# Reordering the indexer stream, the taps and the search's paced work, and moving q's gain into an eviction, in a one-core decoder step

## The chip, the core and the metric

The kernel runs on one core of one Trainium2 chip. The metric is the device time of one execution in microseconds (us). Each run of three gave one time; their median is used. The profile is one execution recorded by the hardware profiler.

## The reference, cut to what matters

One inference step of a hybrid decoder layer: 1024 prompt rows and 8 sample rows, model width 1024, all in float32. The parts that the change touches are these:

```python
z = rms_norm(x, norm_g) @ w_in                    # q k v gate_a qi ki wi glu_a glu_b gate_c
q = rms_norm(zq per head of 64) * q_g             # k likewise with k_g
score[t, s] = sum_h w[t, h] * relu(qi[t, h] . ki[s] / 8)    # 8 index heads of 64
idx = top_k(causal score, 256)                    # per prompt row, and per sample row over 8192 cached keys
out = softmax(q . k[idx] / 8 + bias) @ v[idx]
conv = silu(layer_norm(depthwise_conv(glu, width 31)))      # 512 channels
y = x + concat(out * silu(gate_a), conv * silu(gate_c)) @ w_out
```

For the prompt the selected keys are not gathered: the 256th largest score of each row is found bit by bit, and a mask is made from it. For the 8 sample rows the positions of the selected keys are computed, and their cached keys and values are fetched.

## The kernel before, in words

Every engine's instructions are written out by hand in program order, and each waits on semaphores; nothing is reordered by a planner. One block per engine: TensorE (PE), ScalarE (ACT), VectorE (DVE), GpSimd (POOL) and SyncE (SP, which issues the plain DMAs). PSUM has eight banks, b0 to b7; `begin(tag, unit)` makes PE wait until the bank's last content has been drained. A float32 matmul shows as two PE instructions.

**The convolution's taps.** `taps` (L1319) does 31 taps for each of four groups of 128 channels on DVE, one `scalar_tensor_tensor` of 128x1024 each, into an accumulator `ctmp`. Each tap waits for the one just before it. Between the taps stand small pieces of the sample's work; one of them (L1373) waits for a matmul that `own_score` (L658) issues on PE behind the first v projection.

**The stream.** The cached index keys come in 8 turns. POOL fetches four tiles `cin` of 128x1024, `cached_turn(n)` (L1306) transposes them on DVE into `ct`, `cached(n)` (L684) multiplies each of the four on PE in a 32-column tile of its own (into b6) and then does `weigh(n-1)` (L678, into b7), ACT applies relu (`cached_out`, L1101) and stores the weighted scores to the buffers `sc16a` and `sc16b` (`scores_out`, L1094), from where SP writes them to DRAM. Alongside, the prompt's index scores are computed in 40 chunks: `CHUNKS` (L439) lists (i, hp, a), where i is the block of 128 rows (2 to 7), hp a pair of heads and a the column start; a chunk is at most 512 columns wide. `index_scores(n)` (L702) does both heads e of a chunk as two concurrent 64-row tiles into b2/b3 or b4/b5 by turns, `index_relu` (L1114) evicts each to one of four `relu` tiles, and `weighted` (L1379) adds each, times its weight, to the score rows `sc(i)` on DVE. Each `weighted` waits for the one just before it. The v projections (`natural`, L574, eight steps of contraction each) lie between. The loop over nine slots (L715 on PE, L1142 on ACT, L1394 on DVE) sets the order: v of tile s, half of the slot's chunks between its fourth and fifth step, a cached turn, the other half, a second turn. In slots 5 to 7 DVE does a turn before the half of chunks that stands on PE ahead of that turn. `sc16b` lies in the space of block 7's score rows, so the first `weighted` of block 7 waits until the last of it is in DRAM (L1382).

**The search.** DVE and ACT count in 32 rounds how many scores of each row reach a candidate; `group_sum` (L559) adds up the sample's counts with one matmul on PE per round, 34 in all. PE does projections meanwhile: the rest of v, 12 pieces each of gate a and gate c, and the first `K_EARLY` (L491) tiles of k. `pace` (L568) puts the sums among them: one every `COLUMNS_PER_SUM` (L500) columns of moving data, which is the total divided by 35.

**The norms.** A loop over `NORMED`, k tiles 0 to 8 and q tiles 7 to 0 and 8 (the ninth is the sample's rows), projects, squares on ACT (L1204), normalises on DVE (`norm`, L1578: a scaling L1594, then the gain L1598), transposes on PE (`norm_transpose`, L769) and evicts on ACT (`norm_out`, L1170, with the factor -1/8 for q). Into it are threaded the sample's selection (`equal_before` L743, `chosen` L1509, `chosen_before` L748, `ranks` L1519), the masks of the six score blocks, and 16 rank matmuls: `rank_row(s)` (L753) multiplies in a 32-row tile into b6 or b7 by turns, `positions` (L1530) reduces the result on DVE. Four of them follow the projection and the transpose in each of steps 5 to 8. Attention and the output projection come behind.

Of the kernel before, what the change touches and what calls it, by code (L numbers as in the profile page):

```python
# [5 lines left out]
F32 = mybir.dt.float32  # L6
# [4 lines left out]
ALU = mybir.AluOpType  # L11
# [130 lines left out]
def build(nc, offs, x_prompt, x_sample, cache_k, cache_v, cache_ki, state_conv, page_table, rel_bias, norm_g,  # L142
# [73 lines left out]
    sc16 = [sb("sc16a", [16, 32, 2, 16], F32, rKV), sb("sc16b", [16, 32, 2, 16], F32, rSC + 12800)]  # L216
# [66 lines left out]
    gqB = sb("gqB", [P, 2, HD], F32)  # L283
    ss = sb("ss", [P, 16], F32)
# [80 lines left out]
    zn_ready = sem("zn_ready")  # L365
    zn_out = [sem(f"zn_out{i}") for i in range(2)]
# [79 lines left out]
    FIRST_SLOT, SLOTS = 5, NT + 1  # L446
    CACHED_AT = {1: (0,), 4: (1,), 5: (2, 3), 6: (4, 5), 7: (6, 7)}

    def chunks_in(s):

        last = sum(1 for x in CHUNKS if x[0] < NT - 1)
        if s == SLOTS - 1:
            return range(last, len(CHUNKS))
        k, n = s - FIRST_SLOT, SLOTS - 1 - FIRST_SLOT
        return range(max(k, 0) * last // n, max(k + 1, 0) * last // n)

    def cached_in(s):

        return CACHED_AT.get(s, ())

    def halves(s):

        c = chunks_in(s)
        return c[:len(c) // 2], c[len(c) // 2:]
# [11 lines left out]
    NTAP = len(DVE_CHUNKS) * CW  # L476

# [13 lines left out]
    K_EARLY = 4  # L491
# [23 lines left out]
    def _(pe):  # L515
# [199 lines left out]
        for s in range(SLOTS):  # L715
            one, two = halves(s)

            def between():
                for n in one:
                    index_scores(n)  # L720

            if s < NT:
                natural("v", s, 2, between)
            else:
                between()
            if s == 0:
                own_score()
            for n in cached_in(s)[:1]:
                cached(n)
            for n in two:  # L730
                index_scores(n)
            for n in cached_in(s)[1:]:
                cached(n)
# [35 lines left out]
        def norm_transpose(n):  # L769
            g, t = NORMED[n]  # L770
            if t == NT:
                return
            wait(zn_ready, n + 1)
# [129 lines left out]
        def query_rows(n):  # L903

            r = (n - K_FROM) // 2
            if 0 <= r < 16 and r % 2 == 0:
                b = r // 2
                wait(zn_ready, len(NORMED))
# [106 lines left out]
    def _(act):  # L1015
# [98 lines left out]
        def index_relu(n):  # L1114

            for e in range(2):
                tag = ("ix", n, e)
                u = 2 * n + e
# [5 lines left out]
        def evacuate(g, m):  # L1124
# [12 lines left out]
            if g == "gc":  # L1137
                a, n = piece_rows(m)
                piece_out(g, m, gcT[:, m // 3, a:a + n], sT[:, 3], ACT.Silu)


        for s in range(SLOTS):  # L1142
            one, two = halves(s)
            for n in one:
                index_relu(n)
            if s < NT:
                evacuate("v", s)
            for n in cached_in(s)[:1]:
                cached_out(n)
            for n in two:  # L1150
                index_relu(n)
            for n in cached_in(s)[1:]:
                cached_out(n)
# [16 lines left out]
        def norm_out(n):  # L1170
            g, t = NORMED[n]
            if t < NT:
# [86 lines left out]
    def _(v):  # L1259
# [32 lines left out]

        v.wait_ge(pt_in, 32)
# [25 lines left out]
        def taps(lo, hi):  # L1319
            for m in range(lo, hi):  # L1320
                c, j = DVE_CHUNKS[m // CW], m % CW
# [4 lines left out]
                if j == 0:  # L1326
                    v.wait_ge(u_done, 3 * c + 3)
                src = uT[:, c, j:j + SEQ]
                acc_ = ctmp[:, m // CW % 2, :]
                if j == 0:  # L1330
                    ins = vec.tensor_scalar(acc_, src, chw[:, c, 0:1], chw[:, c, CW:CW + 1], ALU.mult, ALU.add)
                else:
                    v.wait_ge(taps_done, m)
# [45 lines left out]
        def weighted(n):  # L1379
# [4 lines left out]
            for e in range(2):  # L1384
                u, h = 2 * n + e, 2 * hp + e
                src, dst = relu[:, u % 4, 0:width(n)], sc(i)[:, a:a + width(n)]
                v.wait_ge(*plan.drained(("ix", n, e)))
                if h == 0:
                    vec.tensor_scalar(dst, src, wI[:, i, 0:1], None, ALU.mult).then_inc(relu_used, 1)
                else:  # L1390
                    v.wait_ge(relu_used, u)
                    vec.scalar_tensor_tensor(dst, src, wI[:, i, h:h + 1], dst, ALU.mult, ALU.add).then_inc(relu_used, 1)  # L1392

        for s in range(FIRST_SLOT, SLOTS):  # L1394
            one, two = halves(s)
            for n in cached_in(s)[:1]:
                cached_turn(n)
            for n in one:
                weighted(n)
            for n in cached_in(s)[1:]:  # L1400
                cached_turn(n)
            for n in two:
                weighted(n)

# [173 lines left out]
        def norm(n):  # L1578
# [15 lines left out]
            vec.tensor_tensor(o, z, nrs[0:r, :].unsqueeze(2).broadcast_to([r, H, HD]), ALU.mult).then_inc(plan.drain_sem(("z", g, t)), 1)  # L1594
            v.wait_ge(*plan.drained(("z", g, t)))
# [63 lines left out]
        def decode_piece(n):  # L1659
            if n == 11:  # L1660

                v.wait_ge(zs_in, 16 * 2)
                v.wait_ge(zn_ready, len(NORMED))
# [174 lines left out]
    def _(g):  # L1838
# [54 lines left out]
        g.wait_ge(zn_ready, len(NORMED))  # L1893
# [18 lines left out]
    def _(sp):  # L1912
# [35 lines left out]
        load_w(1)  # L1948
        sp.dma_start(rb0[:, :], rel_bias[0:1, :].broadcast_to([NB, H])).then_inc(own_bias_in, 16)
# [117 lines left out]
```

## Time and profile before

| | |
|---|---|
| median of three runs | 1021.0 us (1017.45 to 1022.96) |
| the profiled execution | 1022.88 us |
| its span, first to last instruction | 1021.0 us |
| busy: PE, DVE, ACT, POOL | 918.9, 690.4, 348.6, 84.4 us |
| mean granted TensorE clock | 0.947 of full speed |

The span falls into stages: loading and normalising x (to 33 us), projections with the convolution's taps beside them (to 264 us), the stream (264 to 364 us), the search (364 to 507 us), the norms and the sample's selection (507 to 698 us), attention (698 to 943 us) and the rest of the output projection. Times in rows are microseconds from the span's start. A row of the timeline merges neighbouring instructions of one group: start, length, engine, line, operation, tiles, shapes, count, and in brackets the idle time before it and what ended it.

### The profile page before, as it was taken

How to read it: one execution, taken by the hardware profiler on the slowest of the kernel's cores; microseconds unless marked ns; L12 is line 12 of the kernel's file. 1: busy time of each engine (PE TensorE's matmuls, PEld its weight loads, DVE VectorE, ACT ScalarE, POOL GpSimd, SP SyncE). 2: the span in 40 equal slices, each digit the busy share in tenths (PEclk: the TensorE clock that was granted, in tenths of full speed). 3: DMA queues.
4: the chain of work that ended last, by engine and by line, in shares of the span. 5: the costliest groups of instructions: out<-in, count | busy, mean ns of one | idle time of the engine just before them, and what ended most of it. 6: DMA issues, size and time to landing. Idle time of an engine off the chain costs nothing.

```text
span 1021.0 us, 11394 instructions
## 1 busy us (share of the span) xinstructions
PE 918.9 (90%) x3952; PEld 508.5 (50%) x3952; DVE 690.4 (68%) x1532; ACT 348.6 (34%) x750; POOL 84.4 (8%) x89
## 2 busy tenths in 40 slices
PE   3999999999988679999969898797697889999998
PEld 2866666664332236666534244453465555445432
DVE  4218999998587788888898888956587564332101
ACT  6311101101344568888600000313855363321000
POOL 0120112001133000000000000001011010310000
PEclk9899999999999979999989799798799799999999
DMA  8272011213255050020030000005021111321111
GB/s 298 92 206 27 1 47 39 84 47 119 83 167 168 16 177 30 1 83 1 0 103 32 11 31 1 1 1 214 21 64 52 32 35 39 124 83 41 64 63 43
DMA packets 35459, 69.90 MB, mean 68 GB/s; under 512 B 9625, under 2 KB 12097, under 8 KB 35393
## 3 DMA queue, kind: packets, MB, share of 16 engines
q1 hardware_dynamic: 28233, 43.99, 13.3%
q0 software_dynamic: 7168, 25.17, 7.6%
q8 instruction: 32, 0.52, 0.2%
q14 instruction: 26, 0.21, 0.1%
HBM read 58.52 MB, written 11.11 MB: 68 GB/s over the span
## 4 chain that ended last, share of the span: by engine, by line
PE 78%; DVE 13%; ACT 3%; issue 3%; DMA 1%; SPq 1%; DVEq 0%; POOL 0%; ACTq 0%; POOLq 0%
PE ps L529 74%; PE ps L532 5%; DVE SC L1392 2%; DVE ct L1314 1%; DMA xn<-in_x_prompt 1%; DVE pv L1570 1%; ACT PTs L1018 1%; DVE eqm L1420 1%; ACT uT L1191 1%; DVE LB L1571 1%; DVE uT L1776 0%; ACT relu L1122 0%; ACT sqj L1031 0%; DVE junk L1420 0%; DVE zN L1594 0%
## 5 line engine op out<-in xcount | busy, mean ns | idle before, releaser
L529 PE MATMUL ps<-xT,W 128*128 128x344 f32 x960 | 286.9, 457 | 0.0
L529 PEld LDWEIGHTS ps<-xT,W 128*128 128x128 f32 x960 | 180.9, 191 | 90.8 <-issue 3.5
L529 PE MATMUL ps<-W,xT 128*128 128x512 f32 (+3 forms) x576 | 224.8, 546 | 0.0
L1340 DVE SCALAR_TENSOR_TENSOR ctmp<-uT,chw,ctmp 128x1024 f32<-128x1024 f32 x116 | 153.0, 1319 | 4.0
L529 PEld LDWEIGHTS ps<-W,xT 128*128 128x128 f32 (+1 forms) x576 | 95.8, 188 | 114.4 <-issue 113.8
L1159 ACT ACTIVATE sgj<-SC,cand,sense 128x1024 bf16<-128x1024 f32 (+2 forms) x96 | 104.4, 1088 | 25.8 <-DVE cand L1474 20.8
L1018 ACT ACTIVATE PTs<-ps 128x512 f32<-128x512 f32 (+3 forms) x96 | 43.0, 483 | 128.2 <-PE ps L532 123.5
L1807 DVE TENSOR_TENSOR ps<-ps,TP 128x256 f32<-128x256 f32 (+1 forms) x64 | 26.4, 412 | 69.4 <-PE ps L529 69.0
L1204 ACT ACTIVATE nsq<-ps 128x512 f32<-128x512 f32 (+1 forms) x18 | 10.7, 596 | 163.2 <-DVE nss L1583 115.8
L532 PE MATMUL ps<-Cc,Pm 128*128 128x128 f32 x288 | 47.3, 304 | 17.6 <-ACT PTs L1018 17.0
L529 PE MATMUL ps<-W,uT 128*128 128x512 f32 x128 | 60.1, 613 | 0.0
L529 PE MATMUL ps<-W,qT 128*128 128x512 f32 x128 | 58.8, 601 | 0.0
L1812 DVE CUSTOM_DVE_ANT_0 Pm<-ps,SC 128x1024 f32<-128x1024 f32 (+7 forms) x64 | 48.5, 758 | 9.9 <-PE ps L532 7.9
L532 PEld LDWEIGHTS ps<-Cc,Pm 128*128 128x128 f32 x288 | 34.6, 154 | 40.8 <-issue 39.0
L1420 DVE TENSOR_SCALAR_CACHE_REDUCE junk<-SC,cand 128x768 bf16<-128x768 f32 (+2 forms) x67 | 54.6, 815 | 0.0
L1787 DVE TENSOR_TENSOR resid<-resid,ps 128x512 f32<-128x512 f32 (+1 forms) x18 | 12.3, 684 | 60.8 <-PE ps L529 60.8
L1218 ACT ACTIVATE Pm<-Pm,mn 128x1024 f32<-128x1024 f32 (+7 forms) x64 | 49.5, 774 | 9.4 <-DVE mn L1812 8.8
L1885 POOL DMA_INDIRECT KVr<-in_cache_k,idx x16 | 16.0, 1000 | 438.3 <-DVE zq L1598 336.9
L529 PE MATMUL ps<-kiT,qiT 64*128 64x512 f32 (+3 forms) x160 | 37.0, 570 | 15.6 <-ACT relu L1122 15.1
L1392 DVE SCALAR_TENSOR_TENSOR SC<-relu,wI,SC 128x512 f32<-128x512 f32 (+3 forms) x70 | 45.9, 656 | 7.6 <-ACT relu L1122 0.8
L1852 POOL DMA_INDIRECT cin<-in_cache_k_idx,pidx x32 | 34.5, 1079 | 179.6 <-DVE ct L1314 141.9
L1122 ACT ACTIVATE relu<-ps 128x512 f32<-128x512 f32 (+3 forms) x80 | 38.5, 524 | 31.4 <-PE ps L529 16.7
(309 smaller groups left out, 1007.6 us busy)
## 6 DMA issues: line engine op xcount, KB each, us to landing
W<-in_w_in SPq DMA_DIRECT2D x8, 2048.0 KB, 8.9
xn<-in_x_prompt SPq DMA_DIRECT2D x8, 512.0 KB, 7.7
W<-in_w_out SPq DMA_DIRECT2D x1, 4096.0 KB, 13.7
resid<-in_x_prompt SPq DMA_DIRECT2D x16, 256.0 KB
out<-resid SPq DMA_DIRECT2D x16, 256.0 KB
out<-V SPq DMA_DIRECT2D x8, 256.0 KB
out<-zN SPq DMA_DIRECT2D x8, 256.0 KB, 2.0
bias_rows<-tprow SPq DMA_DIRECT2D x1, 1536.0 KB
```

What stands on the lines that cost most here:

```text
L529: return nc.tensor.matmul(out, lhsT, rhs, start=start, stop=stop)
L532: return nc.tensor.transpose(out, in_, ident[0:n, 0:n])
L1018: nc.scalar.activation(out, in_, func, scale=scale).then_inc(plan.drain_sem(tag), 1)
L1122: nc.scalar.activation(relu[:, u % 4, 0:width(n)], pt(tag)[:, 0:width(n)], ACT.Relu, scale=HD ** -0.5).then_inc(plan.drain_sem(tag), 1)
L1159: last = nc.scalar.activation(sgj[:, j, 0:s.shape[1]], s, ACT.Sign, bias=cand[:, j:j + 1].bitcast(F32), scale=sense[:, j:j + 1], accum_out ...
L1218: nc.scalar.activation(Pm[:, n % 3, 0:L], Pm[:, n % 3, 0:L], ACT.Exp, bias=mn[:, n % 4:n % 4 + 1], scale=-1.0, accum_out=sums[:, n:n + 1]) ...
L1340: ins = vec.scalar_tensor_tensor(conv[:, c, :] if j == CW - 1 else acc_, src, chw[:, c, j:j + 1], acc_, ALU.mult, ALU.add)
L1392: vec.scalar_tensor_tensor(dst, src, wI[:, i, h:h + 1], dst, ALU.mult, ALU.add).then_inc(relu_used, 1)
L1420: last = vec.tensor_scalar((eqm, junk)[q % 2][:, 0:s.shape[1]], s, against(j), 0.0, op, ALU.add, accum_out=cnt[:, j:j + 1] if j < 6 else c ...
L1807: link(vec.tensor_tensor(s[:, L - bw:L], s[:, L - bw:L], TP[:, h, BAND - bw:BAND], ALU.subtract))
L1812: vec.tensor_tensor_reduce(out=Pm[:, n % 3, 0:L], in0=s, in1=m, scale=1.0, scalar=3.0e38, op0=ALU.add, op1=ALU.min, accum_out=mn[:, n % 4: ...
L1852: pool.indirect_dma_start(out=cin[:, ch % 4, :], out_offset=None, in_=pages_ap, in_offset=bass.IndirectOffsetOnAxis(ap=pidx[:, ch % 8, ch ...
```

## The change

- **Stream.** v tiles 0 to 4 and cached turns 0 and 1 come first. Then PE does two chunks, cached turn 2, half of v5, six chunks with the next turn behind the sixth, the other half of v5, six more chunks and a turn, and so on to v7. On DVE turn 2+j stands ahead of chunk 6j, on PE behind chunk 6j+1. For blocks 4 to 7 the two chunks of a head pair are evicted and added by turns, and a `weighted` waits only for the last one on the same columns. `sc16b` moves to the space of `gcT`.
- **Taps.** 19 taps of the first channel group alone, then taps of neighbouring groups by turns, and 19 of the last alone; a tap waits for its own group's last.
- **Rounds.** `K_EARLY` goes from 4 to 2.
- **Rank matmuls.** In twos: both banks are awaited first; the first two of four stand between the halves of the projection.
- **q's gain.** For the prompt's q, DVE no longer multiplies by the gain; it is loaded per partition (`qgc`), scaled once, and used as the eviction's scale.

```diff
-    FIRST_SLOT, SLOTS = 5, NT + 1
-    CACHED_AT = {1: (0,), 4: (1,), 5: (2, 3), 6: (4, 5), 7: (6, 7)}
...
+    V_AHEAD = 5
+    def sums_order():
+        order, n = [], 0
+        while n < len(CHUNKS):
+            two = CHUNKS[n][0] >= 4
+            order += [(n, 0), (n + 1, 0), (n, 1), (n + 1, 1)] if two else [(n, 0), (n, 1)]
+            n += 2 if two else 1
+        return order
+    SUMS = sums_order()
+    TURN_AT = {2 + 6 * j: 2 + j for j in range(6)}
+    TURN_BEFORE = {6 * j: 2 + j for j in range(6)}
...
+    ALONE = 19
+    def tap_order():
+        order, at_ = [(0, j) for j in range(ALONE)], [ALONE, 0, 0, 0]
+        for c in range(3):
+            while at_[c] < CW:
+                order += [(c, at_[c]), (c + 1, at_[c + 1])]
+                at_[c] += 1
+                at_[c + 1] += 1
+        return order + [(3, j) for j in range(at_[3], CW)]
...
-    K_EARLY = 4
+    K_EARLY = 2
...
+        for t in range(V_AHEAD):
+            natural("v", t, 2)
+            if t == 0:
+                own_score()
+            if t == 1:
+                cached(0)
+        cached(1)
+        def stream(lo, hi):
+            for n in range(lo, hi):
+                index_scores(n)
+                if n + 1 in TURN_AT:
+                    cached(TURN_AT[n + 1])
+        done = [0]
+        def half_turn():
+            stream(done[0], done[0] + 6)
+            done[0] += 6
+        stream(0, 2)
+        done[0] = 2
+        for t in range(V_AHEAD, NT):
+            natural("v", t, 2, half_turn)
+            half_turn()
+        stream(done[0], len(CHUNKS))
...
-        def rank_row(s):
+        def rank_rows(one, two):
             wait(made["rank_selectors"], 1)
-            b, tl = RANKED[s]
-            r = 32 * (b // 2)
-            o = begin(("gr", s), f"b{6 + s % 2}")
-            mm(o[:, :], OH[r:r + 32, b % 2, tl * P:(tl + 1) * P], dM[r:r + 32, 0:SEG]).then_inc(plan.fill_sem(("gr", s)), 1)
+            for s in (one, two):
+                begin(("gr", s), f"b{6 + s % 2}")
+            for s in (one, two):
+                b, tl = RANKED[s]
+                r = 32 * (b // 2)
+                mm(pt(("gr", s)), OH[r:r + 32, b % 2, tl * P:(tl + 1) * P], dM[r:r + 32, 0:SEG]).then_inc(plan.fill_sem(("gr", s)), 1)
...
         for n, (g, t) in enumerate(NORMED):
+            s0 = 4 * (n - 5)
             if n >= K_EARLY:
-                natural(g, t)
+                natural(g, t, between=(lambda: rank_rows(s0, s0 + 1)) if 5 <= n <= 8 else None)
...
             if 5 <= n <= 8:
-                for s in range(4 * (n - 5), 4 * (n - 4)):
-                    rank_row(s)
+                rank_rows(s0 + 2, s0 + 3)
...
+                if g == "q":
+                    act.wait_ge(q_weight, 1)
                 copy(dst[:, :, t * P:(t + 1) * P], pt(("tr", g, t)).rearrange("p (c n) -> p c n", c=4), ("tr", g, t),
-                     scale=1.0 if g == "k" else -HD ** -0.5)
+                     scale=1.0 if g == "k" else qgc[:, 0:1])
...
+        v.wait_ge(q_weight_in, 32)
+        vec.tensor_scalar(qgc[:], qgc[:], -HD ** -0.5, None, ALU.mult).then_inc(q_weight, 1)
         v.wait_ge(pt_in, 32)
...
-            if (i, hp, a) == (NT - 1, 0, 0):
-                v.wait_ge(scd_out[1], 128)
...
+        for n in range(len(CHUNKS)):
+            if n in TURN_BEFORE:
+                cached_turn(TURN_BEFORE[n])
+            if n % 2 == 0:
+                for u in range(2 * n, 2 * n + 4):
+                    weighted(u)
...
+            if g == "q" and t < NT:
+                return
             v.wait_ge(*plan.drained(("z", g, t)))
...
         load_w(1)
+        for half in range(2):
+            sp.dma_start(qgc[64 * half:64 * half + 64, :], qg[0:1, :].rearrange("a d -> d a"), allow_slow_non_contiguous=True).then_inc(q_weight_in, 16)
```

ACT's order follows PE's: it evicts the four score tiles of a pair of chunks, then the cached turn behind them, then v5, v6 and v7 behind chunks 7, 19 and 31.

## Rows read from the trace of the kernel before

**Rows 1.** The page's part 4, the chain that ended last, by engine.
```profile
PE 78%; DVE 13%; ACT 3%; issue 3%; DMA 1%; SPq 1%; DVEq 0%; POOL 0%; ACTq 0%; POOLq 0%
```

**Rows 2.** Busy time of two stretches: us, PE, PEld, DVE, ACT, POOL, clock, DMA, GB/s.
```profile
270.00:311.00 41.00, 33.68 (x150) 12.25 (x150) 33.46 (x47) 20.70 (x47) 14.18 (x13) 1.00 0.51 161
...
312.00:316.00 4.00, 4.00 (x21) 0.90 (x18) 3.48 (x6) 1.19 (x2) 0.00 (x0) 0.57 0.68 240
```

**Rows 3.** Waits from 186 to 364 us: who for whom, us, times, longest.
```profile
DVE ct L1314 <- PE ps L529: 13.7, 4, 6.1
...
DVE SC L1389 <- DMA decode_scores<-sc16b: 5.6, 1, 5.6
```

**Rows 4.** Timeline of the stream on DVE: turn 2, turn 7, the search's start.
```profile
263.69 4.62 DVE L1314 STREAM_TRANSPOSE ct<-cin 128x1024 f32<-128x1024 f32 x4 [6.10 <-PE ps L529]
...
330.57 4.62 DVE L1314 STREAM_TRANSPOSE ct<-cin 128x1024 f32<-128x1024 f32 x4 [2.75 <-PE ps L529]
...
363.51 0.06 DVE L1448 MEMSET sense<- 128x4 f32 x1 [0.60 <-POOL SC L1880]
```

**Rows 5.** Timeline of the stream on PE and ACT, 261 to 281 us.
```profile
261.68 1.95 PE L529 MATMUL ps<-ct,Qb 128*32 128x512 f32 x16
...
263.42 1.02 PE L529 MATMUL ps<-drelu,Wb 128*16 128x512 f32 x2
...
264.37 3.70 PE L529 MATMUL ps<-W,xT 128*128 128x512 f32 x8
...
268.00 1.56 PE L529 MATMUL ps<-kiT,qiT 64*128 64x384 f32 x8
...
271.89 1.13 PE L529 MATMUL ps<-kiT,qiT 64*128 64x512 f32 x4 [0.25 <-ACT relu L1122]
...
273.02 1.16 ACT L1122 ACTIVATE relu<-ps 128x512 f32<-128x512 f32 x2 [0.39 <-PE ps L529]
...
279.28 1.99 PE L529 MATMUL ps<-kiT,qiT 64*128 64x512 f32 x8
```

**Rows 6.** The page's part 5, the additions to the score rows.
```profile
L1392 DVE SCALAR_TENSOR_TENSOR SC<-relu,wI,SC 128x512 f32<-128x512 f32 (+3 forms) x70 | 45.9, 656 | 7.6 <-ACT relu L1122 0.8
```

**Rows 7.** Timeline of DVE among the taps.
```profile
81.16 39.86 DVE L1340 SCALAR_TENSOR_TENSOR ctmp<-uT,chw,ctmp 128x1024 f32<-128x1024 f32 x29
121.06 1.28 DVE L1340 SCALAR_TENSOR_TENSOR uT<-uT,chw,ctmp 128x1024 f32<-128x1024 f32 x1
122.26 0.81 DVE L1331 TENSOR_SCALAR ctmp<-uT,chw 128x1024 f32<-128x1024 f32 x1
...
232.05 0.16 DVE L1374 TENSOR_TENSOR SD<-ps,Cc 128x1 f32<-128x1 f32 x1 [3.84 <-PE ps L529]
```

**Rows 8.** Timeline of the search on DVE: its first and last of 32 candidates.
```profile
368.38 0.17 DVE L1464 TENSOR_SCALAR cand<-cand 128x7 uint32<-128x7 uint32 x1
...
504.71 0.17 DVE L1474 SCALAR_TENSOR_TENSOR cand<-tk,candx 128x7 uint32<-128x7 uint32 x1
```

**Rows 9.** The search's wait for the group sum, by line: busy, mean ns, idle before.
```profile
L1470 DVE SCALAR_TENSOR_TENSOR tk<-ps,sgn 128x1 uint32<-128x1 f32 x31 | 4.9, 158 | 15.6 <-PE ps L529 15.5
```

**Rows 10.** Timeline behind the search: the last paced projections, the sample's first wait.
```profile
516.21 9.67 PE L529 MATMUL ps<-W,xT 128*128 128x512 f32 x18
...
528.49 0.15 DVE L1511 TENSOR_TENSOR dsc<-cnt,ps 128x1 f32<-128x1 f32 x1
```

**Rows 11.** Timeline of one group of four rank matmuls, step 7.
```profile
578.76 0.75 DVE L1536 TENSOR_SCALAR_CACHE_REDUCE pv<-ps,Cc 128x512 f32<-128x512 f32 x1 [0.74 <-PE ps L529]
...
579.58 2.00 PE L529 MATMUL ps<-dM,OH 32*128 32x512 f32 x4 [0.92 <-DVE pv L1536]
```

**Rows 12.** Timeline of q's first norm, and of attention's first scores.
```profile
643.58 0.69 DVE L1598 TENSOR_TENSOR zN<-zN,gqB 128x512 f32<-128x512 f32 x1
...
644.32 1.12 PE L532 MATMUL ps<-Cc,zN 128*128 128x128 f32 x4 [9.12 <-DVE zN L1598]
...
698.69 1.99 PE L529 MATMUL ps<-kT,qT 64*128 64x512 f32 x8 [2.49 <-DVE zN L1594]
```

More of the change, by code:

```diff
@@ L215, in build @@
     relu = sb("relu", [P, 4, 512], F32, rTP)
-    sc16 = [sb("sc16a", [16, 32, 2, 16], F32, rKV), sb("sc16b", [16, 32, 2, 16], F32, rSC + 12800)]
+    sc16 = [sb("sc16a", [16, 32, 2, 16], F32, rKV), sb("sc16b", [16, 32, 2, 16], F32, rGC)]
     uT = sb("uT", [P, 4, CW - 1 + SEQ], F32, rU)
@@ L365, in build @@
     zn_ready = sem("zn_ready")
+    q_weight = sem("q_weight")
+    q_weight_in = sem("q_weight_in")
     zn_out = [sem(f"zn_out{i}") for i in range(2)]
@@ L444, in width @@
         return min(512, (i + 1) * P - a)
-    FIRST_SLOT, SLOTS = 5, NT + 1
-    CACHED_AT = {1: (0,), 4: (1,), 5: (2, 3), 6: (4, 5), 7: (6, 7)}
[L449 to L464, printed above, removed]
+    V_AHEAD = 5
[9 more added lines that the diff above has]
+    TURN_BEFORE = {6 * j: 2 + j for j in range(6)}
     EVACUATED_EARLY = NT
@@ L713, in index_scores @@
                 mm(pt(("ix", n, e))[:, 0:width(n)], qiT[r, hp, i * P:(i + 1) * P], kiT[r, a:a + width(n)]).then_inc(plan.fill_sem(("ix", n, e)), 1)
[L715 to L726, printed above, removed]
-                own_score()
-            for n in cached_in(s)[:1]:
-                cached(n)
-            for n in two:
-                index_scores(n)
-            for n in cached_in(s)[1:]:
-                cached(n)
+        for t in range(V_AHEAD):
+            natural("v", t, 2)
+            if t == 0:
+                own_score()
+            if t == 1:
[3 more added lines that the diff above has]
+            for n in range(lo, hi):
+                index_scores(n)
+                if n + 1 in TURN_AT:
[10 more added lines that the diff above has]
+        stream(done[0], len(CHUNKS))
         for g, m in STAGE_UNITS:
@@ L772, in norm_transpose @@
                 return
-            wait(zn_ready, n + 1)
+            if g == "k":
+                wait(zn_ready, n + 1)
+            else:
+                wait(*plan.drained(("z", g, t)))
             o = begin(("tr", g, t), f"b{4 + n % 2}")
@@ L907, in query_rows @@
                 b = r // 2
-                wait(zn_ready, len(NORMED))
+                wait(zn_ready, NT + 2)
                 o = begin(("qb", b), "b7")
@@ L1112, in cached_out, with index_relu @@
                 scores_out(7)
-        def index_relu(n):
-            for e in range(2):
+        def index_relu(lo, hi):
+            for u in range(lo, hi):
+                n, e = SUMS[u]
                 tag = ("ix", n, e)
-                u = 2 * n + e
                 act.wait_ge(*plan.full(tag))
@@ L1138, in evacuate @@
                 a, n = piece_rows(m)
+                if m == 0:
+                    act.wait_ge(scd_out[1], 128)
                 piece_out(g, m, gcT[:, m // 3, a:a + n], sT[:, 3], ACT.Silu)
[L1142 to L1153, printed above, removed]
+        for t in range(V_AHEAD):
+            evacuate("v", t)
+            if t == 1:
+                cached_out(0)
+        cached_out(1)
+        for n in range(len(CHUNKS)):
+            if n % 2:
+                index_relu(2 * n - 2, 2 * n + 2)
+            if n + 1 in TURN_AT:
+                cached_out(TURN_AT[n + 1])
+            t = V_AHEAD + (n - 7) // 12
+            if n % 12 == 7 and t < NT:
+                evacuate("v", t)
         ev = EVACUATED_EARLY
@@ L1377, in _, with weighted @@
         taps(NTAP - 8, NTAP)
-        def weighted(n):
+        def weighted(u):
+            n, e = SUMS[u]
             i, hp, a = CHUNKS[n]
-            if (i, hp, a) == (NT - 1, 0, 0):
-                v.wait_ge(scd_out[1], 128)
[L1384 to L1403, printed above, removed]
+            h = 2 * hp + e
+            src, dst = relu[:, u % 4, 0:width(n)], sc(i)[:, a:a + width(n)]
+            v.wait_ge(*plan.drained(("ix", n, e)))
+            if h == 0:
+                vec.tensor_scalar(dst, src, wI[:, i, 0:1], None, ALU.mult).then_inc(relu_used, 1)
+                return
+            for w in range(u):
+                if CHUNKS[SUMS[w][0]][0::2] == (i, a):
+                    last = w
+            v.wait_ge(relu_used, last + 1)
+            vec.scalar_tensor_tensor(dst, src, wI[:, i, h:h + 1], dst, ALU.mult, ALU.add).then_inc(relu_used, 1)
+        for n in range(len(CHUNKS)):
+            if n in TURN_BEFORE:
[3 more added lines that the diff above has]
+                    weighted(u)
         rows = [sc(i) for i in ACT_BLOCKS + DVE_BLOCKS] + [SD[:, :]]
```

15 lines of the change are left out of this document (10 added, 5 removed).

## The prediction

> **What bounds the kernel now.** I read the chain that ended last first: three quarters of it are TensorE (PE), 13% VectorE (DVE) [rows 1]. That is an average over stages, so the second view is the busy time of a stretch. In the stream no engine is full: from 270 to 311 us PE and DVE are each busy some 33 of 41 us, and ACT half [rows 2]. There they hand tiles to each other, and what counts is who waits. The waits say: DVE waits 13.7 us for PE at its cached turns, and once 5.6 us for the DMA of `sc16b` [rows 3]. The timeline then gives the price of each link. In the search, PE's columns pace the rounds (below).
>
> **The stream** carries most of the sum. Before, turn 2 begins on DVE at 263.7 us, turn 7 at 330.6, and the search at 363.5 [rows 4]: 66.9 us for five turns, 32.9 behind the last. Up to turn 2 PE's order is unchanged and full, so I let it begin at the same time, T.
>
> After the change PE reaches turn 2+j right behind chunk 6j+1, and DVE does that turn ahead of chunk 6j. With four relu tiles PE and ACT are at most a pair of chunks evicted ahead of DVE. So PE stands at the turn when DVE begins it, waits for all four transposes, and everything else on PE, half a v projection included, is queued behind. From T:
>
> - four transposes, 4.62 us [rows 4], and 0.1 for the hand-over;
> - the four matmuls of the last cached tile: 261.68 to 263.42, 1.74 us, until PE goes on; the older chunk's `weigh`, 0.95 (263.42 to 264.37); half a v, 3.63 (264.37 to 268.00); the next chunk until ACT begins, 1.13 (271.89 to 273.02); its relu, 0.58 [rows 5].
>
> The next relu tile is there at T + 12.8. DVE has had only the four tiles of chunks 6j and 6j+1 behind the transposes, some 2.6 us at 0.656 each [rows 6], 2.0 to 3.4 by width (an estimate from that mean); it stands idle for 5 us in each turn. Then come two pairs of chunks before the next turn. In the new order of eviction the first chunk's bank is free only after the third of four relus, so the next pair follows it by 0.13 + 1.13 us on PE. For 512- and 128-wide chunks: three relus 1.5, PE 1.26, four relus 1.75, DVE's last 0.4: 4.9. A turn takes 12.2 + 4.9 = 17.1 us; with the wider second chunks of blocks 5 and 6 some 17.4, 17.4 and 18.2. The first takes 18.3: PE does two 384-wide chunks while the transposes start, and four chunks with DVE bound follow. Five turns: 88.4 us against 66.9.
>
> Behind turn 7: transposes, cached tile and hand-over 6.5; the two last `weigh`s with an eviction of 0.7 between, 2.6; half of v7 3.6; first chunk 1.1; four pairs at 3.3 to 3.4 us (PE 0.13 + 1.99 for two chunks [rows 5], then two relus) 13.5; DVE's last 0.9: 28.2, against 32.9 with the DMA wait in it, which is gone. The last scores are evicted some 10 us behind turn 7's start, and their way through DRAM is over before that end.
>
> Sum for the stream: +21.5 - 4.7 = **+16.8 us**. Bounds: below, if DVE had its 5 us idle halved in each of five turns, +4; above, if PE's clock falls in the waits, +34 (a rival, below).
>
> **Taps.** DVE does a tap each 1.375 us (39.86 over 29); one that needs nothing of the one before follows it after 1.20 (121.06 to 122.26) [rows 7]. Some 86 of 124 taps get such a neighbour: up to 86 x 0.17 = 15 us of DVE time. None of it reaches the end. Already before, DVE waits 3.8 us at 232.05 for PE's own-score matmul [rows 7], at a place in PE's order that does not move; it will wait longer there. The last 16 taps behind it stay chained, and turn 2 then waits 6.1 us for PE [rows 4]. Cover gone only if PE came 6 us earlier. I take 0; ends 0 and -3.
>
> **Rounds.** From the first to the last candidate are 31 rounds in 136.3 us, 4.40 each [rows 8]. 2472 columns of projections lie between two sums before, 2238 after (86,528 and 78,336 by 35). DVE waits 15.5 us for these sums, 0.50 a round [rows 9], so DVE alone could go at 3.90. PE's pace by columns gives 4.40 x 2238/2472 = 3.98. I take 3.99, a gain of 12.7, less some 0.7 for rounds in which ACT evicts late: -12.0. But two k projections now stand behind the sums and before `equal_before`. 18 instructions take 9.67 us from 516.21, so PE is through at 525.9, while DVE needs its answer at 528.5 [rows 10]. Two more projections are 32 instructions of 0.43 us (3.63 for eight and a fraction [rows 5] says 0.45), some 14, less 0.9 for two fewer left over: PE is through at 539, DVE waits 10.5 us, and nothing else of DVE's may pass. Behind this point DVE and PE go on as before. Net **-1.5**; ends -4 (one projection more, 3.6, off the path) and +3 (rounds that keep 4.2 us).
>
> **Rank matmuls.** The first two of four move between the projection's halves, so DVE's wait of 0.74 before the first reduction goes. The second two now wait for both reductions; before, the third began after the first one, and two in a row took 2.00 us [rows 11]. As one pair they take about 1.1, the length of the two-tile chunk [rows 5]; but they start 0.9 later, so DVE gets the third result some 0.9 later and the fourth about 0.9 too: -0.7 + 0.9 in each of four groups, **+0.5** in all; ends -3 and +3. The Trainium skill (TensorEngine Tiling (Array Packing), Tiling Modes, Key Properties) has tiles work independently and in parallel; by that alone four times 0.9 would go, -3.6. The two-tile chunk agrees with it, but the reductions between the pairs are not on PE.
>
> **q's gain.** Eight multiplications of 0.69 us leave DVE. Two of them stand on the path: PE waits for the first q at 644.32, and the first scores wait for the last z at 698.69 [rows 12]; between them PE is full. **-1.4**; ends 0 and -3. The new loads are two small DMAs behind the second weight load, and DVE's wait for them lies in front of the page indices; DVE's next work behind these needs the first projections, which need all of x, so 0 (up to +2).
>
> **Sum.** 16.8 + 0 - 1.5 + 0.5 - 1.4 = +14.4 us. The profiled execution took 1022.9 us, its span 1021.0; it would be 1037.3. It lies 1.9 over the median of the runs, 1021.0, to which I add the same: **1035 us**.
>
> **The rivals.**
>
> *DVE-bound stream (faster).* If PE did not stand at the turn, the stage would be DVE's own work: 24 transposes at 1.155, 27.7 us, and 80 additions at the mean of [rows 6] less what the new order saves, 49, from 263.7: 340 us, and with 8 us of waits left, 348 instead of 363.5. That is -15, with the small terms 1004 us. It decides if chunk 6j+2 reaches DVE within 3.4 us of the transposes. For it speaks that DVE's waits and the DMA wait are what the trace shows now [rows 3]; against it that 8 us of PE and ACT work stand in that gap. 0.25, for the links that I may see too serially.
>
> *In between.* Idle time of a third of what I count, stage about as long as before: 1018 to 1026. 0.11.
>
> *The clock.* From 312 to 316 us the granted clock was 0.57 [rows 2], close to the lower of the two levels (1.2 GHz of 2.4), behind a stretch in which PE had waited for relu tiles. If each wait at a turn does that, last tile, `weigh` and half v (6.3 us at full clock) cost up to 3 more in each of six: +17, 1052 us. The Trainium skill (TensorE: Matmul & The Clock Gate, Part 1) calls the half clock the idle default that activity releases; the row of 312 to 316 agrees. Against: PE is busy with the first three tiles while it waits. 0.12.
>
> *The twos or the gain do nothing* (the next wait takes their place): +2, inside my range.
>
> **The numbers.** My forecast has 0.52, with a range of its own of 1025 to 1045. Slower by over 0.5% (5 us, about what a measurement of this kernel can tell from no change) are the forecast and the clock, 0.64; within it the case between, 0.11; faster 0.25. The range for 8 in 10 reaches into the fast rival, 1004, and to 1050, most of the clock's case.
>
> **What would show it.** Right: turns on DVE 17 us apart, DVE's waits in the stream named relu and not PE's cached matmuls, PE's named `ct`; search start near 380; rounds at 4.0; a DVE wait of 10 us before L1511; no wait for the `sc16b` DMA. Wrong: turns 13 us apart or less, or the search starting before 363.

## The result, and the profile after

The changed kernel took 1034.5 us (median of 4 runs, 1033.0 to 1035.0), the kernel before 1020.9 in the same comparison: a ratio of 1.0124 on record, interval 1.0081 to 1.0166 (the medians themselves divide to 1.0134). The forecast was 1035, slower. The profiled execution of the changed kernel took 1033.0 us with a span of 1031.2. It is the fastest of its four runs, and the profiled one of before, 1022.9, is within 0.1 us of the slowest of its own, so the two traces stand 10.2 us apart in their spans and the medians 13.7. What follows explains the 10.2.

Cut at the same instructions on DVE and PE, the two traces differ like this (us; the last mark is the end of DVE's last addition, some 2.5 us before either span's end):

```
stage                                              before    after     diff   forecast
start to turn 2 on DVE (taps inside)               263.69   262.96     -0.7      0
turn 2 to turn 7                                    66.88    83.87    +17.0    +21.5
turn 7 to the search's start                        32.94    27.63     -5.3     -4.7
search's start to the sample's first answer        164.98   163.60     -1.4     -1.5
from there to the norm behind the 4th rank group    77.28    78.42     +1.1     +0.5
from there to q's first norm                        33.96    33.94      0        0
from there to attention's first scores              58.96    57.31     -1.6     -1.4
attention and output                               319.86   320.96     +1.1      0
sum                                               1018.55  1028.69    +10.1    +14.4
```

The chain that ended last barely changes; it is an average over stages (compare [rows 1]). After:

```profile
PE 78%; DVE 13%; ACT 4%; issue 3%; DMA 1%; SPq 1%; DVEq 0%; ACTq 0%; POOL 0%; POOLq 0%
```

The busy times of the stream after (columns as in [rows 2]): PE 86 and DVE 73 of 111 us, at a granted clock of 0.98.

```profile
264.00:375.00 111.00, 86.33 (x318) 32.66 (x314) 72.78 (x107) 47.05 (x104) 26.26 (x28) 0.98 0.32 100
```

The waits from 186 to 376 us after, where [rows 3] stood before:

```profile
DVE SC L1427 <- ACT relu L1147: 23.4, 10, 5.6
DVE SD L1408 <- PE ps L541: 13.4, 1, 13.4
DVE SC L1421 <- ACT relu L1147: 12.5, 4, 7.5
DVE ct L1346 <- PE ps L541: 6.1, 1, 6.1
PE ps L541 <- DVE ct L1346: 5.7, 5, 2.1
```

DVE no longer waits for PE at its turns (the 6.1 is turn 2, as before), and the wait for the DMA of `sc16b` is gone. In its place DVE waits 35.9 us for relu tiles, and PE waits for `ct` at each of five turns.

One turn on DVE, and the stage's last marks (as [rows 4]):

```profile
280.24 4.62 DVE L1346 STREAM_TRANSPOSE ct<-cin 128x1024 f32<-128x1024 f32 x4
284.78 3.28 DVE L1427 SCALAR_TENSOR_TENSOR SC<-relu,wI,SC 128x512 f32<-128x512 f32 x4
292.17 0.68 DVE L1421 TENSOR_SCALAR SC<-relu,wI 128x512 f32<-128x512 f32 x2 [4.11 <-ACT relu L1147]
...
296.55 4.62 DVE L1346 STREAM_TRANSPOSE ct<-cin 128x1024 f32<-128x1024 f32 x4
...
346.83 4.62 DVE L1346 STREAM_TRANSPOSE ct<-cin 128x1024 f32<-128x1024 f32 x4
...
374.46 0.06 DVE L1478 MEMSET sense<- 128x4 f32 x1 [0.60 <-POOL SC L1912]
```

And the same turn on PE (as [rows 5]):

```profile
281.62 3.90 PE L541 MATMUL ps<-ct,Qb 128*32 128x512 f32 x12 [2.09 <-DVE ct L1346]
285.02 0.59 PE L541 MATMUL ps<-drelu,Wb 128*16 128x512 f32 x1
...
285.79 1.02 PE L541 MATMUL ps<-ct,Qb 128*32 128x512 f32 x2
286.75 3.70 PE L541 MATMUL ps<-W,xT 128*128 128x512 f32 x8
290.38 1.35 PE L541 MATMUL ps<-kiT,qiT 64*128 64x512 f32 x8
292.93 1.35 PE L541 MATMUL ps<-kiT,qiT 64*128 64x512 f32 x8 [1.21 <-ACT relu L1147]
```

DVE starts its transposes at 280.24 and has only 3.28 us of additions behind them; PE reaches the turn at 279.53, waits 2.09 for the first transposed quarter, and takes until 286.75 for a cached turn and its `weigh` that fill 2.7 us of PE when they need not wait (261.68 to 264.37, [rows 5]). Half a v and a chunk later the next relu tile is there, at 292.17: 11.9 us after the turn began. That is the loop of the forecast (T + 12.8), a little shorter.

Behind the search, PE runs 48 projection instructions in a row and DVE stands for its answer (as [rows 10]; first PE, then DVE):

```profile
514.25 23.66 PE L541 MATMUL ps<-W,xT 128*128 128x512 f32 x48
...
538.06 0.16 DVE L1541 TENSOR_TENSOR dsc<-cnt,ps 128x1 f32<-128x1 f32 x1 [11.67 <-PE ps L541]
```

The search's rounds before it took 3.97 us each ([rows 8]: 4.40). First and last candidate on DVE, and its wait for the sums as in [rows 9]:

```profile
379.33 0.17 DVE L1494 TENSOR_SCALAR cand<-cand 128x7 uint32<-128x7 uint32 x1
...
502.52 0.17 DVE L1504 SCALAR_TENSOR_TENSOR cand<-tk,candx 128x7 uint32<-128x7 uint32 x1
```

```profile
L1500 DVE SCALAR_TENSOR_TENSOR tk<-ps,sgn 128x1 uint32<-128x1 f32 x31 | 4.9, 158 | 1.7 <-PE ps L541 0.7
```

DVE waited 15.5 us for the sums before and waits 0.7 now: in 22 of the 30 intervals from one candidate to the next it takes 3.91 or 3.92 us, and PE's columns no longer pace it.

### The profile page after: what moved, and what is told of

Read it like the earlier page. It is cut to its first block, busy times and chain, and to the rows that moved or that the text cites. A ratio compares the mean times of both kernels' runs of the same rounds, so it can differ in the third digit from the quotient of the medians.

```text
span 1031.2 us, 11403 instructions
## 1 busy us (share of the span) xinstructions
PE 927.3 (90%) x3952; PEld 514.5 (50%) x3952; DVE 672.3 (65%) x1525; ACT 347.7 (34%) x750; POOL 104.4 (10%) x89
## 4 chain that ended last, share of the span: by engine, by line
PE 78%; DVE 13%; ACT 4%; issue 3%; DMA 1%; SPq 1%; DVEq 0%; ACTq 0%; POOL 0%; POOLq 0%
PE ps L541 74%; PE ps L544 4%; DVE pv L1566 1%; ACT relu L1147 1%; DVE pv L1600 1%; DMA xn<-in_x_prompt 1%; ACT PTs L1043 1%; DVE SC L1427 1%; DVE ct L1346 1%; ACT uT L1221 1%; DVE LB L1601 1%; DVE mcum L1526 1%; DVE zN L1624 0%; DVE uT L1808 0%; ACT sqj L1056 0%
## 5 line engine op out<-in xcount | busy, mean ns | idle before, releaser
L1374 DVE SCALAR_TENSOR_TENSOR ctmp<-uT,chw,ctmp 128x1024 f32<-128x1024 f32 x116 | 144.9, 1299 | 1.3
L1427 DVE SCALAR_TENSOR_TENSOR SC<-relu,wI,SC 128x512 f32<-128x512 f32 (+1 forms) x70 | 42.7, 654 | 25.0 <-ACT relu L1147 23.4
L541 PE MATMUL ps<-kT,qT 64*128 64x512 f32 (+3 forms) x192 | 42.9, 554 | 5.4 <-DVE mn L1844 3.6
L541 PE MATMUL ps<-kiT,qiT 64*128 64x512 f32 (+3 forms) x160 | 33.9, 539 | 13.6 <-ACT relu L1147 13.6
```

What stands on the lines that cost most here:

```text
L541: return nc.tensor.matmul(out, lhsT, rhs, start=start, stop=stop)
L1374: ins = vec.scalar_tensor_tensor(conv[:, c, :] if j == CW - 1 else acc_, src, chw[:, c, j:j + 1], acc_, ALU.mult, ALU.add)
```

## The experiments

Each edit is against the changed kernel unless said otherwise; "total" is the median of 4 to 10 runs, or of one where the text says so; stages are read from the one profiled run of each kernel. Before ran beside each group of them at 1020.2 to 1021.5.

**The stream alone.** PE's, ACT's and DVE's order of the stream, and the place of `sc16b`, put back as before:

```diff
-    V_AHEAD = 5
...
-    TURN_AT = {2 + 6 * j: 2 + j for j in range(6)}
-    TURN_BEFORE = {6 * j: 2 + j for j in range(6)}
+    FIRST_SLOT, SLOTS = 5, NT + 1
+    CACHED_AT = {1: (0,), 4: (1,), 5: (2, 3), 6: (4, 5), 7: (6, 7)}
...
```

> The changed kernel with the stream as it was before (order on PE, ACT and DVE, and the place of sc16b); taps, rounds, rank pairs and q's weight stay changed. Theory A (the stream alone costs the time, 11 us by the two profiles; everything else together is about -1): search starts near 363.5 us, total 1019 to 1024 us, that is 10.5 to 15 below the changed kernel and no more than 3 from before. Rival B (part of the loss sits in the other parts, behind the search): the total stays 1027 or more.

Total 1021.7 us, ratio to before 1.0012 (0.9989 to 1.0036). The search starts here:

```profile
365.66 0.06 DVE L1475 MEMSET sense<- 128x4 f32 x1 [0.60 <-POOL SC L1909]
```

The order of the stream costs 12.9 us by the medians, and all other parts together nothing that can be told from zero. Theory A holds, though the search starts 2.2 us later than it gave: DVE waits 7.5 us for the DMA of `sc16b`, 5.6 before. In the two traces the changed kernel is 8.8 us behind at the search's start and 10.3 at attention's first scores; another 3.7 lie in attention, whose code is the same (last section). So the order itself is worth about 10 us.

**Half a v moved away from the turn.**

```diff
...
-        stream(0, 2)
-        done[0] = 2
+        stream(0, 5)
+        done[0] = 5
...
-            t = V_AHEAD + (n - 7) // 12
-            if n % 12 == 7 and t < NT:
+            t = V_AHEAD + (n - 11) // 12
+            if n % 12 == 11 and t < NT:
```

> Only PE's order in the stream is changed: each half v projection stands three chunks behind the cached turn instead of right behind it. Theory A (DVE idles in each turn for a serial chain of transposes, last cached tile, half v, chunk, relu; 11.9 us of it measured, 3.6 of them half v): the chain becomes 8.3 us, DVE's idle time of 4 to 5.6 us per turn falls to 0.5 to 2, turns come 13 to 14 us apart instead of 16.3 to 17.3, the tail behind turn 7 is 2 to 4 shorter; stage -14 to -19, total 1016 to 1021 us. Rival C (half v starves DVE just as well three chunks later): turns stay within 1 us, total 1029 to 1035. Rival D (the wait for the transposes alone is the cost): turns shorter by under 1.5 us, total 1026 or more.

Total 1033.6 us, and the turns come 16.1 to 17.3 us apart: theory A falls. Rivals C and D both allow these numbers, and this run does not tell them apart. DVE's timeline of the turn that stands above:

```profile
280.23 4.62 DVE L1346 STREAM_TRANSPOSE ct<-cin 128x1024 f32<-128x1024 f32 x4
...
288.66 0.68 DVE L1421 TENSOR_SCALAR SC<-relu,wI 128x512 f32<-128x512 f32 x2 [0.62 <-ACT relu L1147]
...
294.93 1.50 DVE L1427 SCALAR_TENSOR_TENSOR SC<-relu,wI,SC 128x128 f32<-128x128 f32 x3 [3.01 <-ACT relu L1147]
296.35 4.62 DVE L1346 STREAM_TRANSPOSE ct<-cin 128x1024 f32<-128x1024 f32 x4
```

DVE's wait behind the transposes falls from 4.11 to 0.62 us, as theory A said, and the same 3 us come back in front of the next turn. A turn is a closed loop: PE's chunks wait for DVE's turn, DVE's next turn waits for PE's chunks. Moving half a v from one place of the loop to another left its length alone.

**DVE's turn earlier.** This opens the loop: the transposes are done while PE still has chunks to do.

```diff
-    TURN_BEFORE = {6 * j: 2 + j for j in range(6)}
+    TURN_BEFORE = {max(0, 6 * j - (2 if j == 1 else 4)): 2 + j for j in range(6)}
```

> Only DVE's order in the stream is changed: its cached turns 4 to 7 stand four chunks earlier, turn 3 two chunks earlier; PE's order stays. Theory A (DVE has too little work between its turn and the first chunk behind PE's turn): PE no longer waits for ct (5.7 us in five waits now, and some 3 more inside each turn), DVE has eight tiles (5.3 us) instead of four behind its transposes: turns 13 to 14.5 us apart, stage -9 to -15, total 1020 to 1026. Rival C (what sets the pace is PE's own sequence, cached, half v, chunks with four relu tiles, wherever DVE's turn stands): turns stay at 16 to 17, total 1031 to 1035. Rival E (the fetch of the next cached pages, which starts with the transposes and takes some 10 us, comes late): DVE waits for the DMA of cin at the turns, total 1024 to 1034.

Total 1020.4 us, 14.1 less. The turns are 10.9 to 14.3 us apart, closer than theory A gave, but 34.7 us lie behind turn 7 (27.6 in the changed kernel), since it now stands four chunks earlier; the search starts at 361.5. PE waits for `ct` no more, and from turn 5 on the cached turn follows the chunks in 1.94 us, `weigh` and half v at once behind it:

```profile
311.15 1.94 PE L541 MATMUL ps<-ct,Qb 128*32 128x512 f32 x16
312.89 1.02 PE L541 MATMUL ps<-drelu,Wb 128*16 128x512 f32 x2
313.84 3.70 PE L541 MATMUL ps<-W,xT 128*128 128x512 f32 x8
```

```profile
361.46 0.06 DVE L1478 MEMSET sense<- 128x4 f32 x1 [0.60 <-POOL SC L1912]
```

So what the new order costs hangs on PE's standing at the turn, the first link of the forecast; theory A holds by total and stage (98.0 for 111.5 us), and C and E fall. The edit does two things at once, though: PE does not stand, and DVE has up to eight tiles behind its transposes instead of four. What each is worth alone was not run.

**Additions chunk by chunk.** The two chunks' relu tiles no longer by turns:

```diff
-            order += [(n, 0), (n + 1, 0), (n, 1), (n + 1, 1)] if two else [(n, 0), (n, 1)]
+            order += [(n, 0), (n, 1), (n + 1, 0), (n + 1, 1)] if two else [(n, 0), (n, 1)]
```

> The changed kernel with one thing changed in the stream: the relu tiles of two chunks are evicted and added chunk by chunk (first chunk's two heads, then the second's), as before, and no longer crosswise. Theory A (PE's turn is a serial sum: 4.5 us standing for the transposes, 2.7 cached tile and weigh, 3.6 half v, and three pairs of chunks in which it waits 1.2 us each for the third of four evictions): a chunk's two banks are free one or two evictions sooner, PE's waits for relu fall from 1.2 to 0.3 to 0.8 us a pair, turns 1 to 2 us shorter; stage -4 to -10, total 1024 to 1031 us. Rival B (DVE's additions set the pace of a pair, and the crosswise order saved DVE a wait of 0.1 between two additions on one block): stage +0 to +3, total 1034 to 1038.

Total 1034.6 us and a stage of 111.6 us for 111.5: rival B by its bounds. Its reason, that DVE's additions set the pace, is not shown: from 264 to 361 us DVE still waits 24.0 us for relu tiles (27.1 in the changed kernel). The waits of PE from 264 to 361 us:

```profile
PE ps L541 <- DVE ct L1346: 9.2, 5, 2.4
PE ps L541 <- ACT relu L1147: 7.5, 10, 1.0
```

Those for relu fell (9.9 in the changed kernel), those for `ct` rose from 5.7 by 3.5: in the closed loop one wait pays for the other.

**The sums before equals and chosen, ahead.**

```diff
-                natural(g, t, between=(lambda: rank_rows(s0, s0 + 1)) if 5 <= n <= 8 else None)
-            if n == 3:
-                equal_before()
+                natural(g, t, between=equal_before if n == 2 else chosen_before if n == 3 else (lambda: rank_rows(s0, s0 + 1)) if 5 <= n <= 8 else None)
...
-            if n == 3:
-                chosen_before()
```

> Behind the search only: PE computes the sums before equals and before the chosen between the halves of the two k projections instead of behind both. Theory A (DVE's 11.67 us of idle time before L1541 stand on the path, because PE has two projections in front of that answer): the wait goes, a wait of 0 to 2 us comes at the next answer, DVE is 7 to 10 us earlier at the first rank reductions; total 1024.5 to 1028. Rival B (PE is what bounds behind the search and the two projections have to be done anyway): DVE's wait reappears at the rank matmuls or at the norms' projections, total 1032 to 1035.

Total 1026.5 us, 8.0 less: theory A, within its bounds. DVE's waits from 505 to 625 us:

```profile
DVE pv L1562 <- PE ps L541: 10.9, 5, 3.4
DVE dsc L1537 <- PE ps L541: 1.4, 1, 1.4
```

10.3 us of the first answer's wait went, and 3.9 came back at the rank reductions (7.0 in the changed kernel), where PE now is the later one. So rival B has more than a third of it.

**Four k projections in the search again.**

```diff
-    K_EARLY = 2
+    K_EARLY = 4
```

> The changed kernel with four k projections in the search again. Theory A (what the rounds gain, DVE loses at L1541): rounds 4.39 us instead of 3.98, search +12.8 us, DVE's wait of 11.67 us at the first answer goes; net +1 to +2 at the norms, total 1034 to 1037 us. Rival B (the rounds' gain is real and the wait would be there anyway): total 1043 or more. Rival C (the wait costs more than the rounds gain): total under 1032.

One run, 1033.8 us. Rounds of 4.36 us, and no wait at the answer:

```profile
539.41 0.15 DVE L1541 TENSOR_TENSOR dsc<-cnt,ps 128x1 f32<-128x1 f32 x1
```

From the search's start to that answer it takes 163.9 us, the changed kernel 163.6, and the rank stage behind it 77.7 for 78.4. Six other kernels with the new stream and two k projections, unchanged in the first of these stretches, took 163.5 to 164.6 us for it, so the 0.3 cannot be told from zero; the 0.8 is about what one more rank pair at the lower clock costs (0.95, rank matmuls, below). What the rounds gain is given back, as A says, but the net loss of 1 to 2 us that it gave does not show, and the total lies 0.2 under its bounds.

**Taps in the old order.**

```diff
...
-                c, j = TAPS[m]
+                c, j = DVE_CHUNKS[m // CW], m % CW
...
-                    v.wait_ge(taps_done, TAPS.index((c, j - 1)) + 1)
+                    v.wait_ge(taps_done, m)
```

> The changed kernel with the taps in the order of before. Theory A (the taps are hidden behind PE): DVE's wait for the own-score matmul falls from 13.4 us to under 5, turn 2 begins at the same time within 1 us (263 us), total 1032 to 1036. Rival B (the new order of taps lets the stream start earlier): turn 2 begins 3 to 8 us later, total 1037 to 1043.

One run, 1036.2 us. The wait for the own score is 5.5 us, just above the bound, instead of 13.4, and from that matmul to turn 2 it is 31.65 us in either kernel (31.64 changed). The turn lies 1.9 us later, outside A's 1 us, but so does the own score, and 1.7 of it is there at the first cached turn already (49.3 for 47.7 us), ahead of all taps; with the new order of taps turn 2 begins at 262.9 to 264.4 us in the other kernels here. So theory A, with a total 0.2 over its bounds; rival B's 3 to 8 us are not there.

```profile
233.22 0.16 DVE L1393 TENSOR_TENSOR SD<-ps,Cc 128x1 f32<-128x1 f32 x1 [5.47 <-PE ps L528]
...
264.87 1.25 DVE L1333 STREAM_TRANSPOSE ct<-cin 128x1024 f32<-128x1024 f32 x1 [6.10 <-PE ps L528]
```

**Rank matmuls in fours again.**

```diff
...
-                natural(g, t, between=(lambda: rank_rows(s0, s0 + 1)) if 5 <= n <= 8 else None)
+                natural(g, t)
...
-                rank_rows(s0 + 2, s0 + 3)
+                for s in range(4 * (n - 5), 4 * (n - 4)):
+                    rank_row(s)
```

> The changed kernel with the rank matmuls in fours behind each projection, as before. Theory A (the pairs cost some 0.3 us a group, since the second pair now waits on PE behind the second half of the projection and the next transposes): from L1541 to the norm behind the fourth group DVE takes 77.3 us instead of 78.4; total 1032 to 1035. Rival B (that 1.1 us has another cause, the two later k projections): 78.2 or more, total 1033 to 1037 us.

The stage takes 77.28 us, exactly that of before, so the pairs cost 1.1 us: theory A for the stage. DVE's wait for rank matmuls, 505 to 625 us, first changed, then in fours:

```profile
DVE pv L1566 <- PE ps L541: 7.0, 4, 2.2
```

```profile
DVE pv L1565 <- PE ps L541: 4.8, 6, 1.8
```

A's reason is not what the trace shows, though. Most of the 1.1 us is TensorE's clock. In two of the four groups of the changed kernel PE waits 4.87 and 4.25 us for DVE's reductions, and the second pair then takes 2.08 us at a granted clock of 0.50, the lower level, where the other pairs take 1.13 (busy times as in [rows 2]):

```profile
560.45 1.13 PE L541 MATMUL ps<-dM,OH 32*128 32x512 f32 x4
575.20 2.08 PE L541 MATMUL ps<-dM,OH 32*128 32x512 f32 x4 [4.87 <-DVE pv L1566]
```

```profile
575.20:577.30 2.10, 2.10 (x5) 0.60 (x5) 0.02 (x1) 0.00 (x0) 0.00 (x0) 0.50 0.00 0
```

DVE waits 2.23 us for such a pair and 1.28 for the others. In fours, before and in this run, one group falls to 0.50, and in pairs with four k projections one (stage 77.7 us). So 0.95 of the 1.1 is one more group at the lower clock, and some 0.2 is left to the pairs.

The total of its one run, 1029.0, is 5.5 lower, which the stage does not explain; see the last section.

**q's weight on DVE again.**

```diff
...
-            if g == "q" and t < NT:
-                return
...
-                     scale=1.0 if g == "k" else qgc[:, 0:1])
+                     scale=1.0 if g == "k" else -HD ** -0.5)
```

> The changed kernel with q's weight multiplied on DVE again (no column of weights, no scale in the eviction). Theory A (only the first and the last of the eight multiplications stood on the path): from the tenth norm on DVE to the first scores 58.7 to 59.2 us instead of 57.3 (59.0 before the change); total 1033 to 1038 us. Rival B (PE is full there and hides all of them): 57.0 to 57.6, total 1031 to 1036 us.

From q's first norm to the first scores 58.4 us (57.3 changed, 59.0 before), so 1.1 us of the 1.6 belong to the weight: between the two theories, nearer to A. The three other kernels whose attention got the same clock as this one (last section) took 57.7 to 58.0 us, though; against them it is 0.5 to 0.8, nearer to B. Its total, 1029.0 in one run, missed both, for the same reason as the one above.

**Both orders together, then two more edits.**

> The changed kernel with both orders that gained alone: DVE's cached turns two to four chunks earlier, and the sums before equals and before the chosen between the halves of the two k projections. Theory A (two separate places on the path, so the gains add: 14.1 and 8.0 us): total 1010 to 1015 us, search start near 361.5, a wait under 2 us before L1541. Rival B (PE is short of time behind the search once it starts earlier): total 1016 or more.

Total 1014.9 us, ratio to before 0.9942 (0.9921 to 0.9962), within theory A's bounds: two places on the path, gains that nearly add (1012.4 if they did). The search starts at 363.0 us, with turn 2 1.0 later than in the kernel with the turns alone.

The next one also puts the last half v behind all chunks:

```diff
-            natural("v", t, 2, half_turn)
-            half_turn()
-        stream(done[0], len(CHUNKS))
+            natural("v", t, 2, half_turn if t < NT - 1 else lambda: stream(done[0], len(CHUNKS)))
+            if t < NT - 1:
+                half_turn()
...
```

> As two_orders, and the second half of the last v projection stands behind the last chunk instead of right behind the last cached turn. Theory A (in the tail no loop closes through DVE any more, so PE's half v of 3.6 us stands in front of DVE's last four pairs; and PE waits 4.5 us for the first candidate's sample at the search's start, which hides it there): search starts 3 to 3.8 us earlier, total 1007 to 1011 us, 2 to 4 below two_orders. Rival B (PE's columns pace the search, so the half v only moves into it): search starts earlier, its last candidate does not; total within 1 us of two_orders.

Total **1008.6 us**, ratio to before 0.9892 (0.9866 to 0.9917): faster than both kernels, by 1.1 and 2.5%. It is 6.3 below the one above, more than the 2 to 4 expected; up to attention's first scores the profiles have 3.9 of it, and attention, 317.2 for 322.4 us, has the rest and more (last section). The search starts 3.7 us earlier and its last candidate ends 4.3 earlier, so rival B falls; PE's wait at its start, 4.6 us in the changed kernel and in the one above, has fallen to 1.4 over two sums.

The last one adds to it the diff of the rank matmuls above.

> As v7_last, with the rank matmuls in fours behind each projection, as before the change. Theory A (pairs cost 1.1 us in four groups): 1.1 us less on DVE between the first answer and the norm behind the fourth group, total 0 to 2 us below v7_last. Rival B (the 5.5 us that the kernel with the old ranks alone was faster in one run lie in the rank stage): total 4 to 6 below v7_last. Theory C (3.7 of those 5.5 us lie in attention, which took 317.3 instead of 321.0 us at another granted clock): as A here, unless the attention falls on that clock again, then 4 to 6 below with the rank stage only 1.1 shorter.

Total 1009.0 us: neither A's bounds nor B's are met. From the first answer to the norm behind the fourth group it takes 79.3 us for 83.2, 4.0 less and not A's 1.1; the answer itself comes 1.4 later, so the norm comes 2.5 earlier. Attention takes 322.4 instead of 317.2 us. In the stage fours are better here too, by more than A gave, and why by that much stays open; the totals tell no theory apart.

## Why the prediction was right

**The stream** was the term that mattered, and its mechanism is shown: the order of the stream alone costs 12.9 us by the medians (10.3 in the traces up to attention), and doing DVE's turn earlier, so that PE finds its transposes done, gives back 14.1. Its size was too high, +16.8 for +11.7 from turn 2 on. The term that failed is "the four matmuls of the last cached tile: 1.74 us", with 0.95 for `weigh` behind it. The row of 16 instructions [rows 5] is all four tiles `cin`, a quarter of the turn each, and not the last one; three quarters run while the transposes still go on, and `weigh` stands among the last quarter's instructions. The transposes end at 284.86, and PE begins half a v at 286.75: 1.9 us for hand-over, last quarter and `weigh`, where the sum had 2.8. Over five turns that is 4.5 us, which is what they fell short by (83.9 for 88.4 us; 16.3 to 17.3 for 17.1 to 18.3 each). The other 0.6 is in the tail (27.6 for 28.2 us), and not by this term: half of v7 begins 9.0 us behind turn 7, 9.1 in the sum, but the last four pairs of chunks come 3.2 us apart on PE where the sum had 3.3 to 3.4:

```profile
355.85 3.70 PE L541 MATMUL ps<-W,xT 128*128 128x512 f32 x8
359.48 1.99 PE L541 MATMUL ps<-kiT,qiT 64*128 64x512 f32 x8
362.73 1.99 PE L541 MATMUL ps<-kiT,qiT 64*128 64x512 f32 x8 [1.26 <-ACT relu L1147]
```

**One reason was too simple**: that half a v is "queued behind" the turn is not by itself the cost, since moving it changed the total by under 1 us. The cost is that the loop is closed.

**Taps**: 0, as forecast; the 10 us that DVE saved became a longer wait for the own score. **Rounds**: 3.97 for 3.99 us, a wait of 11.7 for 10.5, net -1.4 for -1.5. The round and the net met for reasons that the sum did not have: it let PE's columns set the round, and DVE's own work sets it; and with four k projections 1.1 of the 1.4 are there as well (rounds of 4.36 for 4.40 us), so the edit's own net is 0.3, less than the same code differs by from trace to trace. **Ranks**: +1.1 for +0.5, within its ends; 0.95 of it is one more group at the lower clock, for which the sum had no term. At full clock a pair took 1.13 us for its four instructions, as the sum had it. The Trainium skill's rule of independent tiles (TensorEngine Tiling (Array Packing), Tiling Modes, Key Properties) agrees with that, but the -3.6 that it gave by itself did not come, since the reductions stand between the pairs. **q's weight**: -1.6 in the traces, -0.5 to -1.1 in the experiment, for -1.4.

**The rivals.** The DVE-bound stream (1004) supposed a loop that is open. With DVE's turn earlier the search starts at 361.5, not at 348, and DVE still waits 21.6 us for relu tiles, so it isn't DVE's own work that sets the stage even then. The clock fell out: 0.98 through the stream (0.95 before), although PE waited at each turn.

That 1035 met 1034.5 to half a microsecond is partly luck. The stream was 5 us too high, and the medians lie 3.5 us further apart than the two traces from which the terms were taken.

## What to carry to other kernels

Where two engines wait for each other once a turn, write the turn as a loop and ask what runs beside it; work moved within this loop changed nothing, work started one stage earlier opened it. Fewer columns on a paced engine are no gain if the same columns then stand in front of an answer that the other engine needs at once: put that answer between the halves of the moved work. And charge the last of several overlapped pieces, not the group.

## What was not expected of the hardware

Attention is the same code in all these kernels, and it took 315.8 to 322.4 us from its first scores to the end. The difference goes with the clock granted in its first 40 us, where PE waits again and again for DVE and ACT. The changed kernel, and it with the ranks in fours:

```profile
707.73:747.73 40.00, 26.03 (x126) 15.71 (x128) 23.48 (x35) 25.07 (x38) 5.02 (x5) 0.70 0.30 117
715.00:725.00 10.00, 8.14 (x26) 4.32 (x24) 7.17 (x12) 3.76 (x6) 0.47 (x1) 0.51 0.28 112
```

```profile
707.48:747.48 40.00, 25.08 (x150) 15.59 (x152) 25.14 (x36) 26.74 (x40) 5.01 (x5) 0.83 0.30 117
```

At 0.83 attention took 315.8 to 317.3 us (four of the fourteen kernels here), at 0.70 to 0.74 it took 319.9 to 322.4 (the other ten). From 715 to 725 us the first was at 0.51, all but the lower level (1.2 GHz of 2.4), behind 3.6 and 1.9 us of waits. In these two the first scores start 0.25 us apart. Which clock a run gets was not controlled here, so what causes it stays open. The Trainium skill (TensorE: Matmul & The Clock Gate, Part 1) has the half clock as the idle default; the rank pairs, which fell to it behind waits of 4.87 and 4.25 us, agree, and no run here shows why the same waits fall on it in one kernel and not in the other. It means that an edit worth 1 or 2 us in this kernel has to be read in its stage: single totals moved by 5 us for an edit worth 1.1.
